# A trunk layer on eight cores: VectorE and ScalarE work reordered in stage one, and the samples' last steps turned to features on partitions

### Which function is being tuned?

```python
xn = rmsnorm(h, norm_mix)
q, fg, iv, og, ca, cg = split(xn @ w_in)          # six times 512 columns
forget = lb + (1 - lb) * sigmoid(fg)
o = hgrn2_scan(silu(q), 1 - forget, iv, log(forget), s0)   # 4 heads, 128x128 states
o_a = rmsnorm(o, hgrn_out_norm) * silu(og)
u = ca * sigmoid(cg)
o_b = silu(layernorm(conv31(u)))
h = h + concat(o_a, o_b) @ w_out
xn2 = rmsnorm(h, norm_ffn)
h = h + (silu(xn2 @ w_gate) * (xn2 @ w_up)) @ w_down
h = h + sigmoid(rmsnorm(h, norm_ple) @ w_ple_gate) * (p @ w_ple_proj)
y = rmsnorm(h, norm_final)
```

### Which lines change?

In stage one the x norms of tiles 4 to 11 and of the samples are scaled on VectorE, not on ScalarE; all four z scalings of a group are on VectorE for g below 3 (GpSimd had two of them), and stand behind the four scans and the four heads' q and k; ScalarE does og ahead of the z activations; the turns of k and the scores stand ahead of ca; the turn of the samples' x stands later. The samples' V is masked per sequence by ScalarE with 16 small copies per head. From the output projection on, the samples lie with features on partitions: weights are the stationary operand, norms are sums by TensorE in fp32. p is turned by the host. The last tiles of stage three come in another order.

```diff
@@ pe: stage one
             in_block(g, "og")
             in_block(g, "cg")
+            turns_and_scores(g)
+            in_chunk(g, "ca", 0)
+            in_chunk(g, "ca", 1)
             if g < 3:
                 transposes(4 * g + 6, "xT", "xnT")
                 transposes(4 * g + 7, "xT", "xnT")
-            if g == 2:
-                transposes(16, "xT", "xnT")
-            in_chunk(g, "ca", 0)
-            in_chunk(g, "ca", 1)
-            turns_and_scores(g)
...
             transposes(i0 + 3, "x2T", "x2st")
+            if g == 2:
+                transposes(16, "xT", "xnT")
@@ act: stage one
-            ln_out(g - 1, 2)
-            og_act(g, (1,))
-            ln_out(g - 1, 3)
...
-            og_act(g, (3,))
+            og_act(g, (1, 2, 3))
...
-            if g < 3:
-                x_norm(4 * g + 6)
-                x_norm(4 * g + 7)
-            ln_out(g - 1, 0)
-            ln_out(g - 1, 1)
+            for c in range(4):
+                ln_out(g - 1, c)
+            cg_act(g)
@@ dve: stage one
+            if g in (1, 2):
+                x_norm(4 * g + 4)
+                x_norm(4 * g + 5)
...
             log_sums(g, 2)
+            log_sums(g, 3)
+            if g == 3:
+                samples_sums()
             qk_head(g, 1)
-            log_sums(g, 3)
+            qk_head(g, 2)
+            qk_head(g, 3)
+            gains(g)
             if g:
                 z_scaled(g - 1, 0)
...
+                z_scaled(g - 1, 2)
@@ act: samples
+        def v_masked(h):
...
+            for i in range(NSEQ):
+                ins = a(vm[:TS, i, :], VS[:TS, 128 * h:128 * h + 128], AF.Copy, seqmask[:, i:i + 1])
+            ins.then_inc(*N("vm", h))
@@ dve: samples
-            e.tensor_tensor(out=vm[:TS, :, :], in0=VS[:TS, 128 * h:128 * h + 128].unsqueeze(1).to_broadcast([TS, NSEQ, 128]),
-                            in1=seqmask[:].unsqueeze(2).to_broadcast([TS, NSEQ, 128]), op=ALU.mult).then_inc(*N("vm", h))
@@ pe: the samples' norm n, with sq_S (square) on ScalarE, mean_S, gain_S, scaled_S on VectorE, rs_S (power) on GpSimd
+        def sum_S(n):
...
+            for k in range(8):
+                ins = e.matmul(bk[:TS, 0:1], lhsT=squares_S(n)[:, TS * k:TS * k + TS], rhs=ones_f[:, 0:1], start=(k == 0), stop=(k == 7))
+        def spread_S(n):
...
+            e.matmul(bk[:, 0:TS], lhsT=ones_f[:TS, :], rhs=dgS[:], start=True, stop=True).then_inc(*N("rb16", n))
@@ pe: out_proj(16); gates_S has the same form, with wpg and xn3T
+                for n in range(8):
+                    for k in range(8):
+                        ins = e.matmul(bk[:, TS * n:TS * n + TS], lhsT=wout[:, n // 4, k, 128 * (n % 4):128 * (n % 4) + 128], rhs=catS[:, k, :], start=(k == 0), stop=(k == 7))
@@ pe: stage three
+        def down_S():
...
+            for n in range(8):
+                for k in range(22):
+                    ins = e.matmul(bk[:, TS * n:TS * n + TS], lhsT=wd[:, k, 128 * n:128 * n + 128], rhs=hid[:, k, tok(16)], start=(k == 0), stop=(k == 21))
@@ pe: turn3
-            pk = tbank(("pT", i), "pT", i)
-            e.wait_ge(*W("p_in%d" % (i % 2), i))
-            for k in range(2):
-                ins = e.transpose(out=pk[:, k * r:(k + 1) * r], in_=ptok[:r, i % 2, 128 * k:128 * k + 128], identity=ident_b[:r, :r])
-            ins.then_inc(*N("pT_ps", i))
@@ pe: the order of stage three
-        for i in range(NT):
+        for i in range(15):
             down(i, 0)
             if i >= 2:
                 gates(i - 2)
             down(i, 1)
             if i:
                 turn3(i - 1)
-        gates(15)
-        turn3(16)
-        gates(16)
+        down(15, 0)
+        gates(13)
+        down_S()
+        turn3(14)
+        down(15, 1)
+        sum_S(2)
+        gate_half(14, 0)
+        spread_S(2)
+        gate_half(14, 1)
+        turn3(15)
+        gates_S()
+        gate_half(15, 0)
+        sum_S(3)
+        gate_half(15, 1)
+        spread_S(3)
```

More of the change, by code:

```diff
@@ L454, in load_hd @@
                 e.wait_ge(*W("y", i - 4))
-            e.dma_start(out=hd[i % 4][:rows(i), :], in_=h1s[tok(i), :]).then_inc(*Dm("hd_in%d" % (i % 4), i))
+            e.dma_start(out=hd[i % 4][:, 0:512] if i == 16 else hd[i % 4][:], in_=h1sT if i == 16 else h1s[tok(i), :]).then_inc(*Dm("hd_in%d" % (i % 4), i))
         for i in range(4):
             load_hd(i)
-        for i in range(NT):
+        for i in range(15):
             e.wait_ge(*W("y", i))
-            e.dma_start(out=ys if i == 16 else yp[tok(i), :], in_=yb[:rows(i), i % 3, :]).then_inc(*Dm("y_out%d" % (i % 3), i))
+            e.dma_start(out=yp[tok(i), :], in_=yb[:, i % 3, :]).then_inc(*Dm("y_out%d" % (i % 3), i))
             if i + 4 < NT:
                 load_hd(i + 4)
+        e.wait_ge(*W("y", 16))
+        e.dma_start(out=ys, in_=yb[:, 1, 0:512]).then_inc(*Dm("y_out1", 16))
+        for half in range(2):
+            sl = slice(512 * half, 512 * half + 512)
+            e.wait_ge(*W("y", 15, half))
+            e.dma_start(out=yp[tok(15), sl], in_=yb[:, 0, sl]).then_inc(*Dm("y_out0", 15, half))
         for name in ("scp_out", "scs_out", "scs_copy", "shs_out0", "shs_out1", "shp_out", "y_out0", "y_out1", "y_out2"):
@@ L631, in load_p @@
         def load_p(i):
-            if i < 2:
+            if i < 4:
                 e.wait_ge(*W("ff_ps1", NU - 1))
             else:
[L635 to L644, removed]
+                e.wait_ge(*W("pp_ps", i - 4, 1))
+            e.dma_start(out=pT[:, i % 4, :, :rows(i)], in_=(ps_ if i == 16 else pp[i]).rearrange("p (k t) -> p k t", k=2)).then_inc(*Dm("p_in%d" % (i % 4), i))
+        for i in range(4):
+            load_p(i)
+        for i in range(16):
+            if i == 15:
+                rs_S(2)
+            rstd(2, i, W("ss2", i))
+            if 2 <= i < 15:
+                load_p(i + 2)
             if i:
                 rstd(3, i - 1, W("ss3", i - 1))
+        rs_S(3)
+        rstd(3, 15, W("ss3", 15))
     def pe(e):
@@ L785, in out_proj @@
             g, s = divmod(i, 4)
-            r = rows(i)
+            if i == 16:
+                bk = bank(("out", i, 0), "h1", i, 1)
+                e.wait_ge(*W("catS", 3))
+                e.wait_ge(*W("z_actS", 3))
+                for n in range(8):
+                    for k in range(8):
+                        ins = e.matmul(bk[:, TS * n:TS * n + TS], lhsT=wout[:, n // 4, k, 128 * (n % 4):128 * (n % 4) + 128], rhs=catS[:, k, :], start=(k == 0), stop=(k == 7))
+                ins.then_inc(*N("out_ps", i, 1))
+                B.drop(("out", i, 0))
+                return
             for half in range(2):
@@ L791, in out_proj @@
                 for k in range(8):
[L792 to L802, removed]
+                    if half == 0 and k < 4:
+                        e.wait_ge(*W("cat", g, s))
+                    elif half == 0 and s == 0:
+                        e.wait_ge(*W("z_act", g, k - 4))
+                    lhs = cat[:, k % 4, k // 4, 128 * s:128 * s + 128]
+                    ins = e.matmul(bk[:], lhsT=lhs, rhs=wout[:, half, k, :], start=(k == 0), stop=(k == 7))
                 ins.then_inc(*N("out_ps", i, half))
@@ L1092, in down @@
             if half == 0:
-                e.wait_ge(*W("hid", max(k_ for k_, (j, c, n) in enumerate(UNITS) if COLS[c][0] < 128 * i + r)))
+                e.wait_ge(*W("hid", max(k_ for k_, (j, c, n) in enumerate(UNITS) if COLS[c][0] < 128 * i + 128)))
             for k in range(22):
-                ins = e.matmul(bk[:r, :], lhsT=hid[:, k, tok(i)], rhs=wd[:, k, 512 * half:512 * half + 512], start=(k == 0), stop=(k == 21))
+                ins = e.matmul(bk[:], lhsT=hid[:, k, tok(i)], rhs=wd[:, k, 512 * half:512 * half + 512], start=(k == 0), stop=(k == 21))
             ins.then_inc(*N("dn_ps", i, half))
             B.drop(("dn", i, half))
-        def turn3(i):
-            r = rows(i)
-            pk = tbank(("pT", i), "pT", i)
-            e.wait_ge(*W("p_in%d" % (i % 2), i))
-            for k in range(2):
-                ins = e.transpose(out=pk[:, k * r:(k + 1) * r], in_=ptok[:r, i % 2, 128 * k:128 * k + 128], identity=ident_b[:r, :r])
-            ins.then_inc(*N("pT_ps", i))
+        def down_S():
+            bk = bank(("dn", 16, 0), "h2", 16, 1)
+            e.wait_ge(*W("hid", NU - 1))
+            for n in range(8):
+                for k in range(22):
+                    ins = e.matmul(bk[:, TS * n:TS * n + TS], lhsT=wd[:, k, 128 * n:128 * n + 128], rhs=hid[:, k, tok(16)], start=(k == 0), stop=(k == 21))
+            ins.then_inc(*N("dn_ps", 16, 1))
+            B.drop(("dn", 16, 0))
+        def turn3(i):
             pk = tbank(("x3T", i), "xn3T", i)
@@ L1108, in turn3, with gate_half @@
             for k in range(8):
-                ins = e.transpose(out=pk[:, k * r:(k + 1) * r], in_=xn3[i % 2][:r, 128 * k:128 * k + 128], identity=ident_b[:r, :r])
+                ins = e.transpose(out=pk[:, k * 128:(k + 1) * 128], in_=xn3[i % 2][:, 128 * k:128 * k + 128], identity=ident_b[:])
```

(148 more changed lines are left out.)

198 lines of the change are left out of this document (117 added, 81 removed).

### What does the profiler show before the change?

The page is one execution under the profiler, slowest core; times in us unless marked ns, Lnnn a source line. Parts: engine busy times, 40 slices in busy tenths (PEclk is TensorE's granted clock), DMA queues, the critical chain, the costliest instruction groups (busy, mean ns, idle before and its releaser), DMA issues.

```text
span 970.0 us, 16551 instructions; the slowest of 8 cores (966.1 to 970.0 us)
## 1 busy us (share of the span) xinstructions
PE 902.1 (93%) x5547; PEld 461.3 (48%) x5547; DVE 441.1 (45%) x653; ACT 387.9 (40%) x648; POOL 172.2 (18%) x294
## 2 busy tenths in 40 slices
PE   3989979986998999998999999999999999999994
PEld 2444435433543544443574564646554444444442
DVE  3355567474645666689421221222113444444434
ACT  2674775683657355321421111211123333333333
POOL 6312302210311031322110000100001112112211
PEclk9989989997999999999999999999999999999998
DMA  9955628503728483963249952050631132123111
GB/s 183 158 135 125 108 55 208 164 18 81 214 67 158 123 220 112 179 168 95 55 61 170 160 77 34 15 74 1 88 93 32 65 93 90 52 90 94 49 56 55
DMA packets 69530, 98.78 MB, mean 102 GB/s; under 512 B 4091, under 2 KB 52923, under 8 KB 69433
## 3 DMA queue, kind: packets, MB, share of 16 engines
q1 hardware_dynamic: 40009, 68.33, 24.0%
q0 software_dynamic: 29440, 29.40, 21.8%
HBM read 100.83 MB, written 27.13 MB: 132 GB/s over the span
## 4 chain that ended last, share of the span: by engine, by line
PE 75%; DVE 8%; issue 5%; ACT 5%; DMA 4%; POOL 1%; DVEq 0%; ACTq 0%; POOLq 0%; SPq 0%
PE pg L829 27%; PE pg L1095 17%; PE pg L689 10%; PE pg L1120 6%; PE pg L802 5%; PE pg L721 2%; DMA slot<-wu 2%; DVE L L1627 2%; PE pg L1128 1%; ACT xtok L1147 1%; PE pt L671 1%; DMA hist<-sc 1%; DVE ctmp L1861 1%; ACT junk L1147 1%; DMA hst<-xp 1%
## 5 line engine op out<-in xcount | busy, mean ns | idle before, releaser
L829 PE MATMUL pg<-xn2T,slot 128*128 128x512 bf16 (+1 forms) x1600 | 290.8, 343 | 0.9 <-DMA slot<-wu 0.9
L829 PEld LDWEIGHTS pg<-xn2T,slot 128*128 128x128 bf16 x1600 | 155.8, 98 | 131.8 <-issue 7.6
L1095 PE MATMUL pg<-wdn,hid 128*128 128x512 bf16 (+1 forms) x748 | 166.6, 379 | 0.0
L1847 DVE TENSOR_TENSOR hid<-hid,pg 128x512 bf16<-128x512 bf16 (+1 forms) x110 | 65.3, 594 | 205.9 <-PE pg L829 200.7
L1147 ACT ACTIVATE hid<-pg 128x512 bf16<-128x512 f32 (+1 forms) x110 | 57.2, 521 | 237.3 <-PE pg L829 237.2
L1095 PEld LDWEIGHTS pg<-wdn,hid 128*128 128x128 bf16 (+1 forms) x748 | 73.0, 99 | 84.3 <-issue 0.4
L689 PE MATMUL pg<-xnT_odd,win 128*128 128x512 bf16 x256 | 61.8, 397 | 8.9 <-ACT og L1147 7.4
L689 PE MATMUL pg<-xnT_even,win 128*128 128x512 bf16 x256 | 63.0, 405 | 4.6 <-ACT og L1147 3.1
L1120 PE MATMUL pg<-wpgs,xn3T 128*128 128x512 bf16 (+1 forms) x272 | 64.3, 379 | 3.0 <-DVE xn3T L1997 3.0
L1990 DVE TENSOR_TENSOR hd<-hd,pg 128x512 f32<-128x512 f32 (+1 forms) x34 | 23.4, 688 | 82.1 <-PE pg L1095 77.0
L802 PE MATMUL pg<-wout,cat 128*128 128x512 bf16 x256 | 56.4, 379 | 0.2
(11 more groups left out here) (224 smaller groups left out, 1122.2 us busy)
## 6 DMA issues: line engine op xcount, KB each, us to landing
u<-uds SPq DMA_DIRECT2D x64, 135.0 KB, 3.6
hst<-xp SPq DMA_DIRECT2D x16, 512.0 KB, 5.6
h1s<-hst SPq DMA_DIRECT2D x16, 512.0 KB, 4.6
hd<-h1s SPq DMA_DIRECT2D x16, 512.0 KB, 4.2
yp<-yb SPq DMA_DIRECT2D x16, 512.0 KB, 2.9
xst<-xp SPq DMA_DIRECT2D x11, 512.0 KB, 7.6
win<-w_in POOLq DMA_DIRECT2D x5, 1024.0 KB, 23.6
slot<-wg POOLq DMA_DIRECT2D x5, 1024.0 KB, 13.1
```

What stands on the lines that cost most here:

```text
L829: ins = e.matmul(bk[:, :cn], lhsT=w[:, k, 128 * n:128 * n + 128], rhs=xn2T[min(col, 3)][:, k, c0 - 512 * min(col, 3):c0 - 512 * min(col, 3 ...
L1095: ins = e.matmul(bk[:r, :], lhsT=hid[:, k, tok(i)], rhs=wd[:, k, 512 * half:512 * half + 512], start=(k == 0), stop=(k == 21))
L1847: e.tensor_tensor(out=h_, in0=h_, in1=B.at(("ff", k_, 1))[:, :cn], op=ALU.mult).then_inc(*N("hid", k_))
```

### How long did it take before?

| | |
|---|---|
| time, median of 3 runs | 970.84 us (970.58 to 970.99) |
| profiled execution | 971.59 us, span of its slowest core 970.0 us |
| spans of the cores | 966.1 to 970.0 us |
| mean granted clock | 0.979 to 0.983 |
| TensorE (PE) busy | 902.1 us, 93% |
| VectorE (DVE) busy | 441.1 us |
| ScalarE (ACT) busy | 387.9 us |
| GpSimd (POOL) busy | 172.2 us |

### What did the forecast say?

TensorE was taken to set the time, busy for 902.1 of 970.0 us. Terms 12 (stage one) + 4 (samples' feed-forward) + 14.5 (feature-major samples) - 1 (new sums) = 29.5 gave 941 us, range 933 to 951.

### Faster or slower?

New time over old: 0.9669, so faster.

The changed kernel takes 938.9 us, against 970.7 us for the kernel before measured beside it: a ratio of 0.9669 with a 95% interval of 0.9651 to 0.9688, or 31.8 us less. The forecast was 941 us.

The account below looks back on a forecast made before the run.

Parts of the forecast that it names:

- Stage one was to give 12 us: Stage one: shorter TensorE waits for the samples' x and og and less slow clock, 12 us together; called the soft term.
- Its first half: Stage one: the samples' x turned later saves its 5.92 us wait for ScalarE, with 1.5 us of slow clock.
- of the og waits about half: Stage one: about half of the og waits and the other slow stretches goes, counted within the 12 us.
- The scans run ahead of the z scaling, so that ScalarE gets to og sooner: Stage one: scans before z scaling, with x norms off ScalarE, let ScalarE reach og sooner; within the 12 us.
- The samples' mask and the wait for their second norm: Samples' feed-forward stage: ScalarE masks V, ending VectorE's 3.45 us hold of TensorE, and the second norm's wait shortens; 4 us.
- Features on partitions, p by the host and the new end: Feature-major samples, p turns and the end: 14.5 us saved, less about 1 for new fp32 sums and spreads.
- The down product: Samples' down product: 44 matmuls at 225 ns (9.9 us) become 176 at 33 ns (5.8 us), saving 4.1.
- The output projection: Samples' output projection: 3.6 to 2.1 us, part of 3.4 us saved together with the gates and the projection of p.
- The p turns: Turns of p on TensorE, 4.4 us busy and overlapped with their neighbours: about 2.5 us saved.
- The new fp32 sums and spreads: Samples' norms: new small fp32 sums and spreads cost about 1 us.
- The new end: Kernel's end: samples leave it, and two TensorE idle stretches and a shorter last chain give about 4.5 us.
- The strongest other side: VectorE falls behind in stage one, scores wait, ScalarE's copies hold up gates; gain gone, 974 us; chance of slower 0.02.

### Why was the prediction right in its total, and where its terms were off?

The forecast was 941 us, and the kernel takes 938.9. The main cause of the 31.8 us is stage one: with all of stage one's edits and nothing else, the kernel before took 952.7 and 956.3 us instead of 970.7, and its four groups were shorter by 19.6 us on the median of eight cores, while every later stretch kept its length to 0.1 us. The rest is the samples' mask (5 us) and the samples' layout, p and the new end (about 10 us).

- **Stage one was to give 12 us and gave 18.7: the term was too small.** Its first half was sized well. The wait of 5.92 us for the samples' x and the slow matmuls behind it were put at 7.4 us; with that turn alone moved, the second group was 7.1 us shorter and the whole kernel 5.6 us (ratio 0.9942). Its second half, "of the og waits about half", was too low, and it missed what the norms do. The og waits went from 10.5 to 7.8 us in all. Eleven scalings of about 1.14 us leave ScalarE and cost VectorE 0.75 us each. With them alone put back on ScalarE the kernel took 944.9 us, 6.0 more, and the first three groups were 2.4, 3.6 and 1.3 us longer. The first group, where the prediction expected nothing, gave 3.7 us in all, nearly all of it clock: the mean granted clock in it went from 0.96 to 1.00, and its busy TensorE from 64.4 to 61.1 us. In stage one as a whole 12.1 us of idle time went and 6.0 us of busy time, for the same products.
- **"The scans run ahead of the z scaling, so that ScalarE gets to og sooner" was wrong as a source of time.** With the old order of scans put back alone, the kernel took 937.5 to 939.6 us: no difference. The waits for og were 9.0 us in all there against 7.8, so ScalarE did get to og a little later, and stage one was no longer for it. Of the 18.7 us, some 7 are the samples' turn and some 6 to 7 the norms, if the two add up. About 5 are left for og ahead of the z activations, the scores ahead of ca, the samples' v copied by ScalarE (a wait of 1.50 us is gone) and the scalings that left GpSimd; these were not tried one by one, and their shares stay open.
- **The samples' mask and the wait for their second norm were to give 4 us and gave about 6.** Putting the mask back on VectorE made its stretch 5.0 us longer, the whole of its gain, and the wait of 3.45 us came back. ScalarE spends more on it (4.77 us per head in 16 copies, against 2.27 us in one operation), and still the kernel is faster, because VectorE's queue was full there and ScalarE had idle stretches of 3.50 and 2.86 us in the kernel with the mask on VectorE. The wait for the second norm, 1.09 us in the stretch behind, is gone too.
- **Features on partitions, p by the host and the new end were to give 13.5 us net and gave about 9 (the 10.1 us of the last two stretches less that wait): the term was too large, mostly by the new sums and by the end.** No run undid these edits one by one; the sizes are those of the two timelines.

  The down product was to save 4.1 us: 176 matmuls of 64 columns now start within 5.13 us, 29.1 ns apart, where 44 of 512 columns took 9.7, so 4.6 us. The Trainium skill, in "TensorE: Matmul & The Clock Gate", section "Wait — 56ns, not 53.3ns?", puts the start-to-start time of warm matmuls at N / 2.4 GHz plus about 2.5 ns; an estimate from it for 64 columns is 29.2 ns, and this trace agrees. The output projection went from 3.57 to 1.87 us and the samples' gates from 3.5 to 1.9, together 3.3 us where 3.0 were expected.

  The p turns were put at 2.5 us by their busy time; a tile's period went from 14.37 to 14.26 us, 0.11 us for each of 16 tiles, so 1.8. The new fp32 sums and spreads were put at 1 us without a row for it, and this is the step that missed most: each of the three sums holds TensorE for 1.0 us and each spread for 0.35, 4.1 us in all.

  The new end was put at 4.5 us. The two waits of 1.55 and 1.46 us became 0.20 and 1.12 (the last sum waits for ScalarE), and from TensorE's last matmul to the end it is 7.8 us where it was 10.1, so 4.0; but on six of eight cores the granted clock fell, and eight matmuls took up to 3.54 us instead of 1.90, which leaves about 2.4. With that sum moved behind the last gates they took 1.89 us on every core, but the samples' own spread then came last, and stage three was no shorter than where the clock had stayed up (248 us).
- **The strongest other side did not come.** VectorE took the norms and scalings without falling behind. In the kernel before it was idle for 9.7 us in one group and 5.5 us in the next, waiting for ScalarE's square ahead of a group's variance; two norms of each group went into these gaps, and in these groups the waits ahead of the variance are gone. The scores ahead of ca wait 0.9 us in one group; with the norms put back on ScalarE they waited twice 2.88 us on the slowest core, and then for ScalarE, not for VectorE. Nor did ScalarE's sixteen copies per head hold up the gates: the stretch that holds them is 5.1 us shorter.

That the total came within 2.1 us is partly luck: the excess of stage one (6.7 us) and of the samples' mask and wait (2.2) was nearly as large as the shortfall at the end (4.5) and the difference between the stages' sum and the slowest core's time (2.1).

### What carries over to other kernels?

Where TensorE is fed by two in-order queues, look at which of them holds the bank or tile that it waits for, and move small work to the other one, even at a higher price: 2.27 us of VectorE became 4.77 us of ScalarE for each of four heads, and the kernel gained 3.4 us (5.0 in that stretch). An input that comes late and stands in the middle of TensorE's list cost its wait (5.92 us) and the slow matmuls behind it; its turn can stand anywhere before its first use. When a wait is removed, count the matmuls behind it at the upper clock too: a third of stage one's gain was that. And when work leaves the end of the chain, ask what becomes the end in its place: moving the last sum saved 2 us of TensorE and nothing of the time. Before crediting a reordering, put it back alone: of the two edits of stage one that were undone singly, one made no difference.

### What did the runs show of the hardware that was not expected?

- The granted clock can fall after little idle time. In the last 20 us of the changed kernel TensorE was idle for 0.20 us, 1.12 us and some shorter gaps around matmuls of 64 columns and fp32 sums of one column, and on six of eight cores the next eight matmuls took 2.63 to 3.54 us instead of 1.90. In the stretch from 925 to 930 us of the slowest core the mean granted clock was 0.66 of full speed, so TensorE was at the lower of its two levels, 1.2 GHz, for most of it. In three other kernels with the same stage three this fall came on three, four and one of the eight cores, so it varies from one execution to the next. With the sum behind those matmuls all eight cores kept the upper level there, in one execution. What in those 20 us makes the clock fall was not separated.
- An fp32 sum of a single column is not cheap: eight such products are 16 instructions, and they keep TensorE for 1.0 us, as long as 35 bf16 matmuls of 64 columns.
- Sixteen ScalarE copies of 64x128 with a scale from a column take 388 ns each, 4.77 us together, so they start 0.3 us apart. The Trainium skill, in "ScalarE: Activation LUTs", section "What ACT_TABLE_LOAD costs", gives 186 ns plus 0.833 ns per element, about 93 ns more for a pointer operand, and an overlap of about 93 ns between neighbours. An estimate from it for 128 elements is 386 ns each and 293 ns from start to start. The trace agrees: 388 ns and about 298.
